# Branch products in rounded and rest parts, and the modulation's dot products spread differently over the stages

## The diff under test

Branch weights become "split" (rounded and rest parts, three products per tile); the right-hand sides `a_naq`, `a_gq`, `a_cy` are rounded by ScalarE into `branch_hi`, and VectorE writes the rest over them in place. The 48 halves of dots are laid out anew, counted by stage: 3 in `ffn_out0` (was 5), 2 in `cmp` and 2 in `nsa_out` (were none), 1 in `ffn_out1` (was 5), 4 in each of the three gates (was 8), none in `out0` (was 3), 8 in `mlp_in0a` (was none), 5 in `mlp_out0a` (was 6), 10 in `mlp_in0b` (was none), 5 in `mlp_out0b` (as before). The last 16 halves take four dots instead of eight, since the context isn't needed there. GpSimd keeps a second copy of `c` for `nsa_out`. The loops of `mlp_in` in layer 0 are written out on ScalarE and VectorE. The layer norm's squares move to another place of the arena.

```diff
-DOTS_AT = {"ffn_out0": (0, 1, 3, 4, 6), "ffn_out1": (0, 1, 2, 4, 6), "out0": (1, 3, 5), "mlp_out0a": (0, 1, 2, 3, 4, 5), "mlp_out0b": (0, 1, 3, 4, 5)}
+DOTS_AT = {"ffn_out0": (0, 2, 4), "cmp": (0, 1), "nsa_out": (0, 3), "ffn_out1": (0,), "gates00": (1, 2, 3, 6), "gates01": (1, 2, 3, 6), "gates02": (1, 2, 3, 6),
+           "mlp_in0a": (4, 5, 8, 9, 12, 13, 16, 17), "mlp_out0a": (0, 1, 2, 3, 4),
+           "mlp_in0b": (0, 1, 4, 5, 8, 9, 12, 13, 16, 17), "mlp_out0b": (0, 1, 2, 3, 4)}
...
-        if _l == 0:
-            STREAM += [(f"gates{_l}{_b}", 32, SPLIT), ("mod", 32, VECTOR), (f"gates{_l}{_b}", 32, SPLIT), ("mod", 96, VECTOR)]
-        else:
-            STREAM += [(f"gates{_l}{_b}", 64, SPLIT)]
-        STREAM += [(f"branch{_l}{_b}", 32, DIRECT)]
+        STREAM += with_dots(f"gates{_l}{_b}", 64) if _l == 0 else [(f"gates{_l}{_b}", 64, SPLIT)]
+        STREAM += [(f"branch{_l}{_b}", 32, SPLIT)]
...
+LATENT_ONLY = 32
+DOTS_BEFORE = list(itertools.accumulate([8 if i < LATENT_ONLY else 4 for i in range(48)], initial=0))
...
 TensorE, dual(l):
-                    w = raw(f"branch{l}{br}")
...
                     for m in range(KD):
+                        if m % 2 == 0:
+                            w = job(f"branch{l}{br}", m // 2)
                         free(f"branch{l}{br}", m % 4, m // 4)
                         for k in range(KC):
-                            ins = mm(acc[m % 4][:, 0:N], w(m * KC + k), src[:, k, 0:N], start=k == 0, stop=k == KC - 1)
+                            if m == 0:
+                                pe.wait_ge(branch_split, (3 * l + br) * KC + k + 1)
+                            ins = product(acc[m % 4][:, 0:N], w(m % 2 * KC + k), [branch_hi[N][:, k, 0:N], branch_lo[br][:, k, 0:N]],
+                                          k == 0, k == KC - 1)
                         ins.then_inc(acc_full[m % 4], 1)
+                        if m % 2:
+                            job_done()
...
 ScalarE, in the gates of each branch:
+                    for c in range(KC):
+                        go(branch_hi[N][:, c, 0:N], (a_naq, a_gq, a_cy)[br][:, c, 0:N], ACT.Copy).then_inc(branch_rounded, 1)
...
 VectorE, in the gates of each branch:
-                        if l == 0 and g >= 1:
-                            if (br, g) == (0, 1):
-                                dve.wait_ge(c_ready, 6)
-                            mod_half(MOD_FIRST["gates00"] + 8 * br + g - 1, a_c)
+                        if (l, br, g) == (0, 0, 1):
+                            dve.wait_ge(c_ready, 6)
+                        dots(f"gates{l}{br}", g, a_c)
+                        if g == 3 + (br > 0):
+                            for c in range(KC):
+                                dve.wait_ge(branch_rounded, (3 * l + br) * KC + c + 1)
+                                o = (a_naq, a_gq, a_cy)[br][:, c, 0:N]
+                                V.tensor_tensor(branch_lo[br][:, c, 0:N], o, branch_hi[N][:, c, 0:N].bitcast(F32), ALU.subtract).then_inc(branch_split, 1)
...
 VectorE, mlp_in:
-                    for n, j, i in steps(dve, units, peel=int(p == "a")):
+                    for n, j, i in steps(dve, units, peel=int(p == "a") if l else units // BODIES):
...
                             ahead(st, 4 * j, i)
+                        if l == 0:
+                            dots(st, 4 * n, m_c)
                         ahead(st, 4 * j + 1, i)
+                        if l == 0:
+                            dots(st, 4 * n + 1, m_c)
```

More of the change, by code:

```diff
@@ L98 @@
 SPLIT, DIRECT, VECTOR = "split", "direct", "vector"
-DOTS_AT = {"ffn_out0": (0, 1, 3, 4, 6), "ffn_out1": (0, 1, 2, 4, 6), "out0": (1, 3, 5), "mlp_out0a": (0, 1, 2, 3, 4, 5), "mlp_out0b": (0, 1, 3, 4, 5)}
+DOTS_AT = {"ffn_out0": (0, 2, 4), "cmp": (0, 1), "nsa_out": (0, 3), "ffn_out1": (0,), "gates00": (1, 2, 3, 6), "gates01": (1, 2, 3, 6), "gates02": (1, 2, 3, 6),
+           "mlp_in0a": (4, 5, 8, 9, 12, 13, 16, 17), "mlp_out0a": (0, 1, 2, 3, 4),
+           "mlp_in0b": (0, 1, 4, 5, 8, 9, 12, 13, 16, 17), "mlp_out0b": (0, 1, 2, 3, 4)}
+BY_JOB = ("gates00", "gates01", "gates02", "mlp_in0a", "mlp_in0b")
 def with_dots(stage, tiles):
@@ L105, in with_dots @@
     for m in DOTS_AT[stage]:
-        halves = (min(-(-tiles // KD * (m + 1) // JOB) + AHEAD, jobs)) * JOB // HALF
+        reached = m + 1 if stage in BY_JOB else -(-tiles // KD * (m + 1) // JOB)
+        halves = min(reached + AHEAD, jobs) * JOB // HALF
         if halves > done:
@@ L115 @@
           ("ffn_in0", 384, SPLIT), *with_dots("ffn_out0", 192), ("nsa_q", 64, SPLIT), ("nsa_kv", 64, SPLIT),
-          ("nsa_gate", 8, SPLIT), ("nsa_v", 32, SPLIT), ("cmp", 64, DIRECT), ("nsa_out", 64, DIRECT),
+          ("nsa_gate", 8, SPLIT), ("nsa_v", 32, SPLIT), ("mod", 32, VECTOR), ("cmp", 64, DIRECT),
+          ("nsa_out", 16, DIRECT), ("mod", 16, VECTOR), ("nsa_out", 16, DIRECT), ("mod", 16, VECTOR), ("nsa_out", 32, DIRECT),
           ("ffn_in1", 384, SPLIT), *with_dots("ffn_out1", 192)]
@@ L151 @@
 PLACE = {v: HALF_KIND[:v].count(HALF_KIND[v]) for v in range(HALVES)}
-DOTS = 8
 MOD_FIRST, _c = {}, 0
-for _name in ("ffn_out0", "ffn_out1", "gates00", "gates01", "gates02", "out0", "mlp_out0a", "mlp_out0b"):
+for _name in DOTS_AT:
     MOD_FIRST[_name] = _c
-    _c += len(DOTS_AT[_name]) if _name in DOTS_AT else 8
+    _c += len(DOTS_AT[_name])
+assert _c == 48 == len(STAGE_HALVES["mod"])
+LATENT_ONLY = 32
+DOTS_BEFORE = list(itertools.accumulate([8 if i < LATENT_ONLY else 4 for i in range(48)], initial=0))
 assert _c == 48 == len(STAGE_HALVES["mod"])
@@ L229, in steps @@
         yield n, n % BODIES, n // BODIES
[L230 to L234, removed]
+    if turns > peel:
+        with eng.Fori(peel, turns) as i:
+            for j in range(BODIES):
+                n = i * BODIES + j
+                body(n)
+                yield n, j, i
     for j in range(count - turns * BODIES):
@@ L315, in program, with place @@
             pass
+        with ExitStack() as over:
+            def place(name, floats, kind=F32R):
+                return over.enter_context(nc.sbuf_tensor(name, [P, floats], kind))
+            place("below_cy", 5376, F32)
+            cy_lo = place("cy_lo", KC * S2)
+            place("below_naq", 4096, F32)
+            naq_lo, gq_lo = place("naq_lo", KC * S2), place("gq_lo", KC * S2)
+            place("below_hi", 17104 - 15616, F32)
+            hi_rows = place("branch_hi", 48 + KC * S2)
+        branch_hi = {n: hi_rows[:, at:at + KC * S2].rearrange("p (c t) -> p c t", t=S2) for n, at in ((S, 48), (S2, 0))}
+        branch_lo = [v[:].rearrange("p (c t) -> p c t", t=S2) for v in (naq_lo, gq_lo, cy_lo)]
         hid_hi = sb("hid_hi", [P, KF1 * S + 128], F32R)
@@ L360, in program @@
         n_c = (part(14112, D), part(15136, D))
+        n_c2 = (part(2048, D), part(2048 + D, D))
         n_hv = part(13088, 2 * KV, P)
@@ L377, in program @@
         s_p = part(17152, 4, S2)
+        ln_sq = part(0, KC, S2)
         n_pT = part(14112, 4, S2)
@@ L429, in program @@
         dve_step, act_step, pool_step = sem("dve_step"), sem("act_step"), sem("pool_step")
-        c_landed, c_ready, mod_summed = sem("c_landed"), sem("c_ready"), sem("mod_summed")
+        c_landed, c_ready, mod_summed, c_copied = sem("c_landed"), sem("c_ready"), sem("mod_summed"), sem("c_copied")
         rpb_ready, rpb_place = sem("rpb_ready"), sem("rpb_place")
@@ L437, in program @@
         rotated, centred = sem("rotated"), sem("centred")
+        branch_rounded, branch_split = sem("branch_rounded"), sem("branch_split")
         out_ready, out_stored = sem("out_ready"), sem("out_stored")
@@ L481, in free @@
                 else:
-                    sp.wait_ge(mod_summed, turn * SLOTS * DOTS + (PLACE[o] + 1) * DOTS)
+                    sp.wait_ge(mod_summed, DOTS_BEFORE[PLACE[o] + 1])
             v = 0
@@ L488, in _ @@
                 while v >= SLOTS and e + SLOTS <= HALVES and all(
-                        HALF_TILES[w] == HALF and HALF_TILES[w - SLOTS] == HALF and HALF_KIND[w - SLOTS] == HALF_KIND[v - SLOTS]
+                        HALF_TILES[w] == HALF and HALF_TILES[w - SLOTS] == HALF and HALF_KIND[w - SLOTS] == HALF_KIND[v - SLOTS] != VECTOR
                         for w in range(e, e + SLOTS)):
@@ L586, in _ @@
                 add_square(x[:, k, S:S2], ctx_sum, ctx_one, k == 0, ctx_squared if k == KD - 1 else None)
+            pool.wait_ge(c_ready, 2)
+            pool.wait_ge(operand_ready, KL + 2)
+            for s in range(2):
+                nc.gpsimd.tensor_copy(n_c2[s], n_c[s]).then_inc(c_copied, 1)
             pool.wait_ge(o_free, len(attention_jobs()) // 4)
@@ L1069, in between @@
                                 pe.wait_ge(act_operand_ready, aoper.next())
-                                ins = mm(psO[:, 0:N], ones[:], s_p[:, c, 0:N], start=c == 0, stop=c == KC - 1)
+                                ins = mm(psO[:, 0:N], ones[:], ln_sq[:, c, 0:N], start=c == 0, stop=c == KC - 1)
                             ins.then_inc(ln_summed, 1)
```

(78 more changed lines are left out.)

## What the kernel has to compute

```python
sh1, sc1, g1, sh2, sc2, g2 = split((silu(c) @ w_mod[l] + b_mod[l]), 6)           # latent
csh1, csc1, cg1, csh2, csc2, cg2 = split(silu(c_ctx) @ w_mod[l] + b_mod[l], 6)   # context
...
br_a = silu(layernorm(conv(u))) @ w_conv_out[l]
br_b = na_latent(...) @ w_na_out[l]
br_c = gqa_latent(...) @ w_gqa_out[l]
y = sigmoid(ga) * br_a + sigmoid(gb) * br_b + sigmoid(gc) * br_c
x = x + g1 * (y @ w_out[l])
x = x + g2 * swiglu(modulate(rmsnorm(x), sh2, sc2), w_ffn_in[l], w_ffn_out[l])
# the context xc goes the same way in layer 0 alone
```

## Baseline

| | us |
|---|---|
| median of 3 runs | 2228.31 (2223.77 to 2228.97) |
| profiled execution, own time | 2219.34 |
| its span | 2217.5 |
| TensorE busy | 2062.2 (93%) |
| VectorE busy | 1531.4 (69%) |
| ScalarE busy | 842.3 (38%) |
| GpSimd busy | 385.4 (17%) |
| mean granted TensorE clock | 0.968 |

### Profiler output for the unedited kernel

The page is one execution under the profiler, slowest core; times in us unless marked ns, Lnnn a source line. Parts: engine busy times, 40 slices in busy tenths (PEclk is TensorE's granted clock), DMA queues, the critical chain, the costliest instruction groups (busy, mean ns, idle before and its releaser), DMA issues.

```text
span 2217.5 us, 33708 instructions
## 1 busy us (share of the span) xinstructions
PE 2062.2 (93%) x12860; PEld 1769.9 (80%) x12860; DVE 1531.4 (69%) x2851; ACT 842.3 (38%) x1337; POOL 385.4 (17%) x342
## 2 busy tenths in 40 slices
PE   6899999879999799988899999999997898999998
PEld 6799999748999678746576578888887875999998
DVE  7668899395889669876887873274367867446554
ACT  4633444273344332375311232222223337524443
POOL 0003324002334510000000032200233000003322
PEclk9999999889999799999999989999998999999999
DMA  6355566304556422101455532243243320435552
GB/s 236 120 190 190 189 244 213 144 1 165 184 182 247 153 84 96 57 1 73 174 211 192 194 133 95 95 171 133 97 151 141 133 77 1 153 149 187 197 190 95
DMA packets 46988, 318.10 MB, mean 143 GB/s; under 512 B 5008, under 2 KB 8080, under 8 KB 9488
## 3 DMA queue, kind: packets, MB, share of 16 engines
q1 hardware_dynamic: 45568, 309.58, 38.2%
q0 software_dynamic: 1296, 6.82, 0.8%
HBM read 315.33 MB, written 1.05 MB: 143 GB/s over the span
## 4 chain that ended last, share of the span: by engine, by line
PE 57%; DVE 29%; ACT 5%; issue 5%; DMA 3%; POOL 1%; DVEq 1%; SPq 0%; ACTq 0%; POOLq 0%
PE ps L625 54%; DVE w_lo L1491 8%; DVE ps L1511 8%; ACT arena L1116 3%; DMA ring<-wstream 2%; PE ps L870 2%; DVE arena L1647 1%; DVE arena L1645 1%; DVE small L1689 1%; ACT w_hi L1116 1%; DVE ps L1643 1%; DVE arena L1709 1%; DVE ps L1656 1%; DVE ps L1678 1%; DVE arena L1861 1%
## 5 line engine op out<-in xcount | busy, mean ns | idle before, releaser
L625 PE MATMUL ps<-h_hi,w_hi 128*128 128x256 f32 (+1 forms) x2616 | 837.8, 320 | 37.5 <-DVE h_lo L1478 12.4
L625 PE MATMUL ps<-h_lo,w_hi 128*128 128x256 f32 (+1 forms) x2616 | 824.6, 315 | 0.0
L625 PE MATMUL ps<-h_hi,w_lo 128*128 128x256 f32 (+1 forms) x2616 | 823.7, 315 | 0.0
L1491 DVE TENSOR_TENSOR w_lo<-ring,w_hi 128x1024 fp32r<-128x1024 f32 x433 | 554.8, 1291 | 359.5 <-ACT w_hi L1116 358.6
L1116 ACT ACTIVATE w_hi<-ring 128x1024 fp32r<-128x1024 f32 x433 | 448.5, 1054 | 543.1 <-PE ps L625 431.1
L625 PEld LDWEIGHTS ps<-h_hi,w_hi 128*128 128x128 f32 x2616 | 497.5, 190 | 82.0 <-issue 21.9
L625 PEld LDWEIGHTS ps<-h_lo,w_hi 128*128 128x128 f32 x2616 | 497.8, 190 | 33.9 <-issue 1.2
L625 PEld LDWEIGHTS ps<-h_hi,w_lo 128*128 128x128 f32 x2616 | 497.6, 190 | 33.0
L1116 ACT ACTIVATE arena<-ps 128x512 f32<-128x512 f32 (+2 forms) x246 | 140.9, 575 | 455.4 <-PE ps L625 409.9
L1511 DVE SCALAR_TENSOR_TENSOR ps<-ring,arena 128x512 f32<-128x512 f32 x384 | 269.3, 780 | 0.0
L625 PE MATMUL ps<-arena,ring 128*128 128x256 f32 (+2 forms) x840 | 217.8, 420 | 21.2 <-DMA ring<-wstream 7.6
(11 more groups left out here) (177 smaller groups left out, 1753.4 us busy)
## 6 DMA issues: line engine op xcount, KB each, us to landing
ring<-wstream SPq DMA_DIRECT2D x290, 1024.0 KB, 4.8
arena<-c_in POOLq DMA_DIRECT2D x7, 512.0 KB, 4.5
arena<-rpb POOLq DMA_DIRECT2D x2, 1536.0 KB, 8.5
x<-x_in SPq DMA_DIRECT2D x2, 1024.0 KB, 12.2
out<-arena SPq DMA_DIRECT2D x8, 128.0 KB, 2.0
cst<-consts SPq DMA_DIRECT2D x1, 928.0 KB, 11.9
prm<-params SPq DMA_DIRECT2D x1, 580.0 KB, 10.6
ring<-wstream SPq DMA_DIRECT2D x1, 512.0 KB, 3.6
```

The lines of the kernel that those rows point to most:

```text
L625: ins = nc.tensor.matmul(*a, **k)
L1491: V.tensor_tensor(w_lo[:, job % SPLITS, :], raw_job(job), w_hi[:, job % SPLITS, :].bitcast(F32), ALU.subtract).then_inc(weights_ready, 1)
```

## Expected

The prediction took TensorE to bound the places where the change acts, with VectorE a near second. Its terms, 20 + 10 + 8 + 5 - 3 = 40 us, gave 2188 us, 8 in 10 between 2168 and 2208.

## Timing with the edit

The kernel now needs 2.5% less time.

| | before | after |
|---|---|---|
| median | 2227.28 us (4 runs, 2223.77 to 2228.97) | 2171.56 us (4 runs, 2169.15 to 2175.02) |
| profiled execution, own time | 2219.34 us | 2175.02 us |
| its span | 2217.5 us | 2173.2 us |
| mean granted TensorE clock | 0.968 | 0.966 |

The ratio is 0.9753, with a 95% interval of 0.9737 to 0.9769: 55.7 us by the medians.

A forecast was written before the change was run, and what follows sets the result against it.

The forecast's parts named there:

- A branch product of layer 0 costs 28.5 us direct and 21.8 us in three, 20 us in all: Layer 0's three branches: three rounded products per tile instead of plain float32 save 6.7 us a branch, 20 us together.
- Half of it, 10 us, in layer 1: Layer 1's three branches, with 256 columns: the three rounded products save half of layer 0's 20 us, 10 us.
- The new rounding and rest work hides beside the products: Branches: the added rounding and rests, four jobs and four column blocks a branch, fit beside the products and cost nothing.
- 8 us for the idle time in the gates: Layer 0's gates keep 12 of 24 halves, about 64 us of VectorE work leave; 8 us counted for TensorE's idle time.
- 5 us in the output stages: The output stage loses its three halves of dots and the feed-forward outputs six, which saves 5 us together.
- The premise that TensorE bounds the places of the change: All places where the change acts: TensorE sets the time there, with VectorE a near second.
- Three us lost in the compression and the attention's output: Two halves of dots newly placed in each of these two stages cost 3 us together, an estimate.
- The dots in the hidden products hide: Feed-forward hidden products: about 42 and 27 us of added VectorE dots cost nothing; with none hidden, 2257 us.

## Review

### Why the time fell as forecast, and for other reasons than forecast

The main cause of the measured 55.7 us is the new layout of the dots (VectorE's products with the modulation's weights): alone, with the branch products left in plain float32, it brought 42.7 us (2224.91 to 2182.22 us), by its profiled execution 23.5 us in feed-forward and output stages, most of it where VectorE had set the pace, and 16.7 us in the gates and branches of layer 0. The three products brought 11 to 13 us on top of it (2182.22 to 2171.56 us, ratio 0.9811 to 0.9753, in two sets of runs); without the layout they made the kernel 23.8 us slower (2248.75 us). The prediction had it the other way round, 30 of 40 us from the products and 10 from the dots. It said 2188 us and 2168 to 2208; that 2171.56 us lies in this range is luck, since errors of up to 20 us in single terms partly cancelled.

- *A branch product of layer 0 costs 28.5 us direct and 21.8 us in three, 20 us in all.* Right in the mechanism, mis-sized: 27.06 against 21.98 us with the new layout, so 15.2 us, of which the output stage behind gave back 1.7 us. (By the medians of two kernels with layer 1 direct it is 19.3 us, 2182.22 to 2162.94; the stages from the gates to the output show 14.4 of them.) The 7.12 us read for 16 matmul records were a piece of the chain of waits and held a share of start and end; without waits a tile takes 0.846 us and not 0.89. The Trainium skill (FP8 and Floating Point Precision, section TensorE Precision Notes) has plain float32 as four passes through the array. The rows agree nearly: 0.846 us against 0.227 us for one rounded product, 3.7 times.
- *Half of it, 10 us, in layer 1.* This step failed. Gates, branches and output of layer 1 took 137.1 us after 135.2 us. The branches gained 1.2, 2.3 and 0.5 us, and the output stage lost 6.4 us. In two other kernels with the same program in layer 1 these stages took 133.7 us, so the part is worth 2 us either way, and 10 us nowhere.
- *The new rounding and rest work hides beside the products.* This failed in layer 1, and is why. At the last branch, the rounding of weights, their rests and the gating wait for one another in turns of 4.9 us for two output tiles; with 256 columns TensorE needs 2.8 us for two (11.3 us for a branch of eight). With that one branch put back to plain float32, the output took 23.3 us instead of 29.7, and the kernel 2161.44 us against 2171.62 us on the same chip. The stages show 5 to 6 us of this; of the profiled executions, 12.1 us apart, another 6.1 us lie ahead of the gates of layer 0, where the program is the same, and are not explained. In layer 0 the same turn took 6.7 us, against the 5.5 us that TensorE needs with 512 columns, and the output stage lost 1.7 us.
- *8 us for the idle time in the gates.* Mis-sized: the layout alone shortened gates and branches of layer 0 from 236.4 to 219.7 us, 16.7 us. The idle time of TensorE was read in two stretches only; in all of gates and branches it was 11.4 us (busy 225.03 of 236.4). The other 5 us are the clock: 10.2 us of this stretch stood at the lower level before, and none with the new layout.
- *5 us in the output stages.* Mis-sized by the most. `ffn_out0` lost 4.5 us, `ffn_out1` 11.5, `mlp_out0b` with its norm 7.2, and `out0` 2.2 with the dots alone: 25 us. The premise that TensorE bounds the places of the change was false in the two largest of them; before, VectorE was busy for 78.39 of 93.30 us in `ffn_out1`, longer than TensorE. The chain of the kernel before says so in four lines, one output tile of `ffn_out1` with its rests (`w_lo`), eight dots (`ps`) and residual (`x`), and then GpSimd:

```profile
734.38 1.63 DVE w_lo L1491
736.02 8.56 DVE ps L1511 x16
744.58 0.29 DVE x L1560
...
744.93 1.53 POOL arena L535
```

- *Three us lost in the compression and the attention's output.* About right in size, but not shown to be the dots: the attention's output took 27.5 us in both, and the stages from the end of `ffn_out0` to it took 157.9 us after 155.2. With the old layout, without dots there, they took 156.5 us in another run, and with the new one 156.2 to 160.0.
- *The dots in the hidden products hide.* This held. Those three stages took 307.1 us before and after, with eighteen halves of dots more in two of them, and 307.2 us with eight dots in each half.

What the prediction had no term for is the clock. The shorter `mlp_out0b` with its norm brought 7.2 us, but the input products and attention of layer 1 behind it, which the change doesn't touch, took 4 us more in the profiled execution, with 33.0 us at the lower of the two clock levels instead of 22.3. Of the five profiled executions with the short `mlp_out0b`, four took 196.9 to 197.7 us there and one 194.5; the three with the long one took 193.5 to 193.6. So the loss mostly goes with the shorter stage; why the clock falls there is open.

The errors of the terms partly cancelled: layer 0's branches and layer 1 came 17 us short of the forecast, the dots 29 us over it, and the clock behind `mlp_out0b` took 4 us. From the forecast 40 us that leads to 48 us in the stages named here. The profiled executions are 44.3 us apart, since other stages took some 3.5 us more; what is missing to 55.7 us lies between the profiled executions and the medians, and no stage shows it.

### What to carry to other kernels

Ask of every stage by itself which engine is busy longest in it before work is moved in or out; a kernel whose TensorE is busy for 93% can still hold stages that VectorE sets, and there work taken from VectorE brings time until TensorE is the limit (in `mlp_out0b`, 18.7 us less of it brought 5.6 us), while the same work put beside long products cost nothing. A cheaper product that needs its operands prepared by other engines is worth its saving only where those engines have room between two tiles: with 512 columns and few dots it paid, with eight halves of dots beside it or with 256 columns at the end of a branch it cost time. At the end of such a chain it may pay to have the next weights prepared before the work that waits on results begins: putting the last branch of layer 1 back to plain float32 did so, but it took away that branch's own weight work too, and the order alone was not tried.

### What the runs showed of the hardware

- A plain float32 matmul tile of 512 columns took 0.846 us (32 tiles in 27.06 us, two records a tile), three float32r products 0.68 us (64 tiles of gates in 43.6 us); at 256 columns 0.426 us (13.62 us a branch) and 0.34 us (256 tiles of layer 1's mlp in 87.0 us).
- The eight dots of a half, 5.3 us elsewhere, took 8.56 us where GpSimd was busy for 7.7 us of the same 8.6 us. Whether the second engine is the reason was not isolated.
- In two stretches in which TensorE had been made to wait the granted clock was lower: 0.80 in the mean in a branch in which it was busy for 29.74 of 43.30 us, and 0.88 in the output stage of layer 1 with waits of 4.6 us in and before it; in the same stage without these waits it was 1.00.
